# One channel tile's prompt taps of a width-31 convolution, moved from VectorE to GpSimd

**Profile.** The page is one execution under the profiler, slowest core; times in us unless marked ns, Lnnn a source line. Parts: engine busy times, 40 slices in busy tenths (PEclk is TensorE's granted clock), DMA queues, the critical chain, the costliest instruction groups (busy, mean ns, idle before and its releaser), DMA issues.

```text
span 1714.2 us, 20811 instructions
## 1 busy us (share of the span) xinstructions
PE 1636.8 (95%) x7914; PEld 1159.7 (68%) x7914; DVE 1398.9 (82%) x1324; ACT 1103.3 (64%) x855; POOL 172.6 (10%) x125
## 2 busy tenths in 40 slices
PE   4999989999999589999999999999999999999996
PEld 1788988888887456666666666666666666666664
DVE  3589999874344679899889898998898989989987
ACT  5255565535123467777777777777778777777775
POOL 2001101000000000120210101201101101012010
PEclk9999999999999789999999999999999999999998
DMA  9832211223243699999999999999999999999994
GB/s 379 330 111 78 67 38 50 74 75 89 85 131 129 270 342 373 388 371 378 384 371 381 383 374 391 365 383 387 368 382 378 380 390 368 377 389 371 376 384 151
DMA packets 142614, 492.59 MB, mean 287 GB/s; under 512 B 11306, under 2 KB 23754, under 8 KB 139505
## 3 DMA queue, kind: packets, MB, share of 16 engines
q1 hardware_dynamic: 137280, 475.75, 73.8%
q0 software_dynamic: 3824, 11.09, 2.9%
q10 hardware_dynamic: 1472, 5.25, 0.8%
HBM read 478.91 MB, written 13.16 MB: 287 GB/s over the span
## 4 chain that ended last, share of the span: by engine, by line
PE 80%; DMA 1%; DVE 1%; ACT 1%; another core or an unknown queue 0%; issue 0%; POOLq 0%; POOL 0%; DVEq 0%; ACTq 0%
PE ps L2004 61%; PE ps L1817 13%; PE ps L1878 2%; PE ps L1930 1%; PE ps L1983 1%; DMA xn_dram<-ring 1%; PE ps L1916 1%; PE ps L1977 0%; DMA ya<-xn_dram,idx_t 0%; DVE ring L1636 0%; PE ps L1751 0%; PE ps L1830 0%; DMA ring<-in_w_out 0%; DVE ring L1182 0%
## 5 line engine op out<-in xcount | busy, mean ns | idle before, releaser
L1556 DVE TENSOR_TENSOR ring_lo<-ring,w_hi 128x2048 fp32r<-128x2048 f32 x384 | 872.1, 2288 | 109.8 <-ACT w_hi L990 109.8
L990 ACT ACTIVATE w_hi<-ring 128x2048 fp32r<-128x2048 f32 x384 | 735.0, 1919 | 258.8 <-PE ps L2004 258.6
L2004 PE MATMUL ps<-w_hi,xe_hi 128*80 128x512 f32 x1024 | 402.9, 393 | 2.1 <-DVE xe_lo L1619 2.1
L2004 PE MATMUL ps<-ring_lo,xe_hi 128*80 128x512 f32 x1024 | 402.2, 393 | 0.0
L2004 PE MATMUL ps<-w_hi,xe_lo 128*80 128x512 f32 x1024 | 400.5, 391 | 0.0
L2004 PEld LDWEIGHTS ps<-w_hi,xe_hi 128*80 128x80 f32 x1024 | 151.6, 148 | 86.2 <-issue 2.7
L2004 PEld LDWEIGHTS ps<-w_hi,xe_lo 128*80 128x80 f32 x1024 | 151.6, 148 | 84.3 <-issue 0.4
L2004 PEld LDWEIGHTS ps<-ring_lo,xe_hi 128*80 128x80 f32 x1024 | 151.7, 148 | 81.1 <-issue 0.4
L2004 PE MATMUL ps<-w_hi,h_hi 128*80 128x512 f32 x512 | 203.1, 397 | 0.0
L2004 PE MATMUL ps<-ring_lo,h_hi 128*80 128x512 f32 x512 | 201.1, 393 | 0.0
L2004 PE MATMUL ps<-w_hi,h_lo 128*80 128x512 f32 x512 | 201.1, 393 | 0.0
(11 more groups left out here) (285 smaller groups left out, 1950.5 us busy)
## 6 DMA issues: line engine op xcount, KB each, us to landing
ring<-in_w_e SPq DMA_DIRECT2D x192, 2048.0 KB, 9.1
ring<-in_w_mod SPq DMA_DIRECT2D x24, 1024.0 KB, 14.8
ring<-in_w_in SPq DMA_DIRECT2D x12, 1024.0 KB, 5.2
ring<-in_w_in SPq DMA_DIRECT2D x16, 512.0 KB, 3.7
xr<-in_x_sample SPq DMA_DIRECT2D x8, 512.0 KB, 5.4
ring<-in_w_rnn_out SPq DMA_DIRECT2D x8, 512.0 KB, 3.8
ring<-in_w_conv_out SPq DMA_DIRECT2D x8, 512.0 KB, 3.8
ring<-in_w_out SPq DMA_DIRECT2D x8, 512.0 KB, 4.3
```

The source lines that it names most:

```text
L990: eng.activation(w_hi[m % 2][:, 2 * half:2 * half + 2, :], chunk(m)[:, 2 * half:2 * half + 2, :], ACT.Copy).then_inc(unit_hi, 1)
L1556: eng.tensor_tensor(w_lo(m)[:, 2 * half:2 * half + 2, :], w, w_hi[m % 2][:, 2 * half:2 * half + 2, :].bitcast(F32), ALU.subtract)\
L2004: ins = eng.matmul(ps[0:CAP, bank + b, :], x[:, k0 + kk, :], w[:, kk, 512 * b:512 * b + 512], start=first and kk == 0 and n == 0, stop=las ...
```

**Old kernel.**

| what | value |
|---|---|
| time of the kernel, median of 3 | 1715.84 us |
| span of the profiled execution | 1714.2 us |
| busy PE, DVE, ACT, POOL over the span | 1636.8, 1398.9, 1103.3, 172.6 us |
| start of turns 1, 2 and 3 on VectorE (copy of the channel tables) | 144.89, 203.30, 261.80 us |
| VectorE's first taps of turn 1, its conv sum | 146.91, 183.03 us |
| last gate product's chain into the output projections | from 281.18 us |
| GpSimd's waits for VectorE's scans in the loop | 146.4 us in 3 waits |

**Task.**

```python
def dwconv_seq(u, w, b, pad_l, pad_r):
    y = lax.conv_general_dilated(u, w[:, None, :], window_strides=(1,), padding=[(pad_l, pad_r)],
                                 dimension_numbers=('NWC', 'WIO', 'NWC'), feature_group_count=C)
    return y + b

def conformer_branch(xv, xg, grid, dw_w, dw_b, ln_g, ln_b):
    u = xv * jax.nn.sigmoid(xg)
    if grid:
        u = dwconv_grid_vertical(u, dw_w, dw_b)
    else:
        u = dwconv_seq(u, dw_w, dw_b, CONV_K // 2, CONV_K // 2)    # CONV_K = 31
    return jax.nn.silu(layernorm(u, ln_g, ln_b))
```

**Patch.** GpSimd makes the prompt part of the second tile's convolution. It copies the tile's 128 prompt columns into a buffer with 15 zeros on either side, multiplies eight shifted windows of it at a time by eight taps (broadcast along the tokens), and adds the products up by halves. VectorE keeps all of the first tile and the second tile's sample columns. ScalarE puts GpSimd's sum into `cu` and adds the bias there. The loop over `pool_channels` is written out, and in GpSimd's order the taps of turn 0 stand before the third store of the modulation rows and the clear of `last`.

```diff
-        cv_odd = vecs[:, 0:2, :]
+        cv_odd = vecs[:, 0, :]
+        tap_sums = vecs[:, 2:4, :]
+        tap_prods = flat(ln_sq)[:, 0:8 * NP].rearrange("p (k c) -> p k c", k=8)
+        glu_pad = flat(ln_sq)[:, 8 * NP:8 * NP + NP + 2 * MID]
+
+        def tap_windows(k0, n):
+            at_k0 = glu_pad[:, k0:k0 + NP]
+            return bass.AP(tensor=at_k0.tensor, offset=at_k0.offset, ap=[at_k0.ap[0], [1, n], [1, NP]])
...
+            def pool_taps(i):
+                eng.wait_ge(cv_copied, i * 2)
+                eng.wait_ge(glu_ready, i * 2 + 2)
+                eng.tensor_copy(glu_pad[:, MID:MID + NP], glu[:, 1, 0:NP]).then_inc(glu_padded, 1)
+                eng.wait_ge(glu_padded, i + 1)
+                eng.wait_ge(cur_ready, i + 1)
+                for k0, n in ((0, 8), (8, 8), (16, 8), (24, 7)):
+                    step.did(eng.tensor_tensor(tap_prods[:, 0:n, :], tap_windows(k0, n),
+                                               cur[:, G_CDW + k0:G_CDW + k0 + n, 1:2].broadcast_to([P, n, NP]), ALU.mult))
+                    step.wait()
+                    step.did(eng.tensor_tensor(tap_prods[:, 0:n - 4, :], tap_prods[:, 0:n - 4, :], tap_prods[:, 4:n, :], ALU.add))
+                    step.wait()
+                    if k0 == 0:
+                        step.did(eng.tensor_tensor(tap_sums, tap_prods[:, 0:2, :], tap_prods[:, 2:4, :], ALU.add))
+                    else:
+                        step.did(eng.tensor_tensor(tap_prods[:, 0:2, :], tap_prods[:, 0:2, :], tap_prods[:, 2:4, :], ALU.add))
+                        step.wait()
+                        step.did(eng.tensor_tensor(tap_sums, tap_sums, tap_prods[:, 0:2, :], ALU.add))
+                    step.wait()
+                eng.tensor_tensor(tap_sums[:, 0, :], tap_sums[:, 0, :], tap_sums[:, 1, :], ALU.add).then_inc(taps_summed, 1)
+                step.restart()
+
+            store_mod_row(0)
+            store_mod_row(1)
+            step.did(eng.memset(glu_pad, 0.0))
+            step.wait()
+            eng.wait_ge(cols_ready, 1)
+            pool_taps(0)
+            store_mod_row(2)
             eng.memset(last[:, :, :], 0.0).then_inc(sum_done, 2)
             eng.wait_ge(mod_row_stored, 16 * 6)
-            with eng.Fori(0, 3) as i:
+            for i in range(3):
                 pool_channels(i)
+                pool_taps(i + 1)
...
-                    eng.activation(cu[:, bass.ds(i * 2, 2), :], cv, ACT.Copy).then_inc(cv_copied, 2)
+                    eng.activation(cu[:, bass.ds(i * 2, 2), NP:N], cv[:, :, NP:N], ACT.Copy)
+                    eng.activation(cu[:, bass.ds(i * 2, 1), 0:NP].rearrange("p o c -> p (o c)"), cv[:, 0, 0:NP], ACT.Copy)
+                    eng.wait_ge(taps_summed, i + 1)
+                    eng.activation(cu[:, bass.ds(i * 2 + 1, 1), 0:NP].rearrange("p o c -> p (o c)"), tap_sums[:, 0, :], ACT.Identity,
+                                   bias=cur[:, G_CDB, 1:2]).then_inc(cv_copied, 2)
...
+                if t and i:
+                    eng.wait_ge(glu_padded, i)
...
             def dve_channels(i, final, short_at):
+                if i:
+                    eng.wait_ge(cv_copied, i * 2)
+                    eng.wait_ge(taps_summed, i)
...
+                    lo = NP if t else 0
+                    step.did(eng.tensor_scalar(cv[:, t, lo:N], glu[:, t, lo:N], cur[:, G_CDW + MID, t:t + 1],
+                                               cur[:, G_CDB, t:t + 1], ALU.mult, ALU.add))
...
                     k, lo, hi, s = ranges[n]
+                    if t and lo < NP:
+                        return
...
-                eng.tensor_tensor(cv[:, :, 0:NP], cv[:, :, 0:NP], cv_odd, ALU.add).then_inc(conv_done, 2)
+                eng.tensor_tensor(cv[:, 0, 0:NP], cv[:, 0, 0:NP], cv_odd, ALU.add).then_inc(conv_done, 2)
```

More of the change, by code:

```diff
@@ L328, in trunk_layer @@
         cv_copied = sem("cv_copied")
+        glu_padded = sem("glu_padded")
+        taps_summed = sem("taps_summed")
         scan_done = sem("scan_done")
@@ L621, in _, with store_mod_row @@
             vec_in(0, 3, taps[P:8 * TAPS31])
-            for i in range(3):
+            def store_mod_row(i):
                 eng.wait_ge(mod_row_ready, i + 1)
@@ L826, in copy_conv @@
                     eng.wait_ge(conv_done, i * 2 + 2)
-                    eng.activation(cu[:, bass.ds(i * 2, 2), :], cv, ACT.Copy).then_inc(cv_copied, 2)
+                    eng.activation(cu[:, bass.ds(i * 2, 2), NP:N], cv[:, :, NP:N], ACT.Copy)
[3 more added lines that the diff above has]
+                                   bias=cur[:, G_CDB, 1:2]).then_inc(cv_copied, 2)
                 if final:
                     copy_conv()
+                    eng.wait_ge(cv_copied, i * 2 + 2)
                     gates_of(0)
@@ L1192, in dve_channels @@
                 eng.wait_ge(glu_ready, i * 2 + (2 if i else 1))
-                if i:
-                    eng.wait_ge(cv_copied, i * 2)
                 behind = {}
                 def start_of(t):
-                    step.did(eng.tensor_scalar(cv[:, t, :], glu[:, t, :], cur[:, G_CDW + MID, t:t + 1], cur[:, G_CDB, t:t + 1],
-                                               ALU.mult, ALU.add))
+                    lo = NP if t else 0
+                    step.did(eng.tensor_scalar(cv[:, t, lo:N], glu[:, t, lo:N], cur[:, G_CDW + MID, t:t + 1],
+                                               cur[:, G_CDB, t:t + 1], ALU.mult, ALU.add))
                     behind[t, "sample"] = behind[t, 0] = step.n
-                    step.did(eng.memset(cv_odd[:, t, :], 0.0))
-                    behind[t, 1] = step.n
+                    if t == 0:
+                        step.did(eng.memset(cv_odd, 0.0))
+                        behind[t, 1] = step.n
                 def tap(n, t):
                     k, lo, hi, s = ranges[n]
+                    if t and lo < NP:
+                        return
                     stream = (k % 2) if lo < NP else "sample"
-                    acc = cv_odd if stream == 1 else cv
+                    acc = cv_odd[:, lo:hi] if stream == 1 else cv[:, t, lo:hi]
                     eng.wait_ge(dve_step, behind[t, stream])
-                    step.did(eng.scalar_tensor_tensor(out=acc[:, t, lo:hi], in0=glu[:, t, lo + s:hi + s],
-                                                      scalar=cur[:, G_CDW + k, t:t + 1], in1=acc[:, t, lo:hi],
+                    step.did(eng.scalar_tensor_tensor(out=acc, in0=glu[:, t, lo + s:hi + s],
+                                                      scalar=cur[:, G_CDW + k, t:t + 1], in1=acc,
                                                       op0=ALU.mult, op1=ALU.add))
```

**Predicted.** VectorE was taken to bound the channel loop, losing 18 us and gaining 8 a turn, 40 us in four; with small corrections for waits, slack and clock, 1716 + 39 = 1755 us, range 1728 to 1785.

**After the run.** New time over old: 1.0214, so slower.

| | kernel before | changed kernel |
|---|---|---|
| median time | 1715.80 us (1714.87 to 1717.59) | 1752.47 us (1752.04 to 1755.04) |
| ratio, 95% interval | | 1.0214 (1.0201 to 1.0226) |
| span of the profiled execution | 1714.2 us | 1750.2 us |
| GpSimd busy over the span | 172.6 us | 254.9 us |

The change costs 36.7 us. The loop's milestones show where: the start of a turn is VectorE's copy of the channel tables, the end of the last one ScalarE's first copy of the scan sums (`y_hi`).

The account below looks back on a forecast made before the run.

Parts of the forecast that it names:

- VectorE sets the pace of the loop, and what it loses is not given back: Channel loop: VectorE busy 21.86 and 21.77 of 22 us; a turn takes about 58 us; the matmul stage behind gives nothing back.
- GpSimd needs about 21 us a turn: GpSimd's products, block additions and copy, 62 blocks of 128 elements: about 21 us a turn, time it has.
- VectorE gains 8 us and loses about 18 us a turn, 10 us net: VectorE saves 30 taps and some of the final sum, but stands still for most of GpSimd's 21 us; 40 us in four.
- Slack at the end of the last turn swallows part: End of the last turn: a few us vanish in slack there and in VectorE's waits of the first turn.
- The gate sigmoids of the first turn wait for the clear of the last states: First turn: gate sigmoids also wait for GpSimd's clear, now behind its taps; a few us.
- TensorE's idle stretches cost some clock: TensorE's longer idle stretches can cost some clock, which was 0.84 in the stretch with most idle time; no us given.
- The other side: Taps not held up as the scan was; VectorE keeps most of its 31 us until TensorE binds; about 1698 us; faster 0.13.

**Why the prediction was right.**

The change made the kernel slower, by 36.7 us (1715.8 to 1752.47 us, ratio 1.0214, 1.0201 to 1.0226), because VectorE, which paces the channel loop, cannot run its taps and short convolutions, all with two inputs in SBUF, while GpSimd reads SBUF for its own taps. With GpSimd's taps made and thrown away, and VectorE doing all its old work, the kernel took 1773.34 us; with clears that only write, for as long, in their place it took 1716.21 us, the time of the kernel before.

Point by point:

- **VectorE sets the pace of the loop, and what it loses is not given back.** Right for a loss: the whole delay, 35.66 us, is there when the output projections behind the loop can run without a stop (281.18 us before, 316.84 us after). Work taken from VectorE is another matter, as the next points show.
- **GpSimd needs about 21 us a turn.** Right: its taps of turn 1 span 20.9 us, with 19.64 us busy.
- **VectorE gains 8 us and loses about 18 us a turn, 10 us net.** The mechanism holds, but both sizes were too high. The loss: a run of VectorE's instructions that takes 7.41 us with GpSimd's products left out takes 21.33 us beside them, 13.9 us more, and the taps that GpSimd made for nobody cost 12.8, 14.6, 14.4 and 13.7 us in the four turns. The prediction missed that after each of GpSimd's instructions one of VectorE's gets in. The gain: against that kernel, in which VectorE does all its old work, the change is shorter by 2.9, 7.0, 8.2 and 1.6 us, so the 8 us came in the two middle turns alone. Net, the change cost 9.8, 7.6, 6.2 and 12.1 us.
- **Slack at the end of the last turn swallows part.** Wrong. The last turn lost most, 12.05 us; with GpSimd's taps in that turn alone the kernel took 1729.67 us, 12.7 us more. GpSimd's taps held VectorE no longer there than in the middle turns (13.7 us against 14.6 and 14.4 us), but the saving was missing: the short convolutions, on which the last gate products wait, fall into GpSimd's stretch, and most of the work that VectorE no longer has comes after them, when TensorE no longer waits for it. Starting GpSimd's taps behind the short convolutions brought 1746.34 us: better by 6 us, and still VectorE's low parts of the weights came late, with a wait of 8.2 us on TensorE.
- **The gate sigmoids of the first turn wait for the clear of the last states.** Wrong: with the clear moved ahead of GpSimd's taps the time stayed at 1752.03 us. They wait for TensorE's gate products.
- **TensorE's idle stretches cost some clock.** Seen, and small: its 16 gate products of the last turn took 6.31 us at the end after 4.62 us before, right behind a stretch in which it was busy for 13.86 of 22 us and the granted clock was 0.84, a mean over its two levels of 1.2 and 2.4 GHz. From 309 to 317 us, where the 16 products run, it was 0.79; before, it was 1.00 around them.
- **The other side: about 1698 us if VectorE is not held up and keeps most of its saving until TensorE binds.** Too low even for its own condition: with GpSimd's products left out it was 1705.54 us. TensorE is then busy for 21.55 to 22.00 of 22 us in turn 1, and VectorE, with less to do, only waits longer: 29.3 us for ScalarE's results in the loop, after 12.4 us before. Most of that falls into the first and the last turn, which together gain next to nothing (0.2 us).

The total (1755 us forecast) is near by luck in its sizes: four turns were to lose 72 us and gain 32 us, and the times of the four turns, added up, give a loss of 55.4 us and a gain of 19.7 us, so two errors of 17 and 12 us nearly cancel. Whether VectorE's operations with one SBUF input are spared was not tried on its own.

**What to carry to other kernels.**

Do not move two-input elementwise work from a saturated VectorE to GpSimd because GpSimd is idle: compare GpSimd's time for it with what VectorE saves, here 20 us against 8 us a turn, and count most of the former (14 us) as lost on VectorE. A helper that does not stop VectorE can gain, if its work lies in its own idle time and not ahead of a copy that others wait for: ScalarE's products, made for three turns in its idle time before the turn, brought 1713.63 us, and 1711.98 us for the two middle turns alone, but 1719.09 us when made a few microseconds later, between the copies of the projections. And price a stage turn by turn, the loss and the gain apart: here the hold cost 13 to 15 us in each turn, but the work taken away gave back 7 to 8 us only where VectorE's whole turn sets the pace, and 2 to 3 us where a short chain at the head of the turn releases the next engine.

**What the runs showed of the hardware.**

- GpSimd's float32 operations that read SBUF and VectorE's two-input operations take turns, one instruction each: five taps of 128 columns took 5.95 us beside GpSimd and 1.51 us alone. GpSimd gives way too: in turn 1 its sum over 128x256 takes 0.72 us at 165.17 us, beside VectorE's taps of 128 columns, and 1.19 us at 174.91 us, beside the short convolution of 644 columns. The Trainium skill, SBUF — State Buffer, section Who interferes with whom, calls the pair of ports that the two engines share an exclusive lock; these rows agree.
- Clears by GpSimd, 84 of 953 ns, cost VectorE nothing (1716.21 us).
- VectorE's tensor_scalar, with one SBUF tensor as input, seems to be held up by GpSimd's reading as well: in the kernel before, the first of turn 1 takes 1.14 us for 640 columns and begins while GpSimd adds the scans, the second 0.47 us and begins when the addition has ended. The first takes 1.05 us in the changed kernel and in the one that only clears, so it is no part of the change's price.
- A GpSimd product with a broadcast factor takes 1.91 us for 128x1024, an addition of two full operands 1.30 us for 128x512: 1.87 against 2.54 ns a column, the start of the instruction included. The operation and the size differ too, so what the broadcast does was not separated.
- ScalarE needs 0.30 us for each product of 128 columns with a per-partition factor (12 in 3.63 us). The Trainium skill, ScalarE: Activation LUTs, section What ACT_TABLE_LOAD costs, gives prices for the start, the factor, a column and the overlap of such instructions from which 0.29 us can be estimated; the trace agrees.
